# Reordering the first-half loop of a hybrid RG-LRU and attention layer

## What was changed

The order of the first half on every engine is rewritten; the arithmetic stays. Scans of sub-step n - 1 go one by one ahead of the convs of n. Squares and loads of x run one sub-step further ahead: blocks 0 and 1 of n + 2 and blocks 2 and 3 of n + 1 belong to sub-step n. Projections of n are cut up: u and two of k first, then the rest between the gates. They use two banks, and the gates two pairs. Keys of sub-steps 4 to 7 are taken out by ScalarE. GpSimd's pieces keep their number for each sub-step, with roots between them at other places. Blocks of V are reloaded one sub-step later.

```diff
         def gbank(n, i):
-            return i % 4 if n < 8 else P(n) + i % 2
+            return i % 2 if n < 8 else P(n) + i % 2
 
         def evac_by_act(n, kind):
-            return kind in "ugs" or (kind == "v" and n != SMP)
+            return kind in "ugs" or (kind == "v" and n != SMP) or (kind == "k" and n < 8)
...
+                sp_V(sp, 7)
...
+            sp_x(sp, 1, 0)
+            sp_x(sp, 1, 1)
             for n in range(8):
-                for blk in range(4):
-                    sp_x(sp, n + 1, blk)
-                if n >= 4:
-                    sp_V(sp, n)
+                sp_x(sp, n + 1, 2)
+                sp_x(sp, n + 1, 3)
+                if n < 7:
+                    sp_x(sp, n + 2, 0)
+                    sp_x(sp, n + 2, 1)
+                if n >= 5:
+                    sp_V(sp, n - 1)
...
-                deep = 4 if n < 8 else 2
+                deep = 2
...
-                    was, wj = groups(n - 1)[len(groups(n - 1)) - 4 + i]
+                    was, wj = groups(n - 1)[len(groups(n - 1)) - 2 + i]
...
-        def gate_bank(n, x):
-            return (4 if n < 8 else P(n)) + x
+        def gate_bank(n, c, x):
+            return (2 + 2 * (c % 2) if n < 8 else P(n)) + x
 
         def pe_gate(pe, n, c):
             src = s_ucb[:, c, :] if n == SMP else ucb[c % 2]
             NT = tokens(n)[2]
             pe.wait_ge(*act_gates.at(n, "ucb", c))
-            if c > 0:
+            if n < 8:
+                if c >= 2:
+                    pe.wait_ge(*dve_gates.at(n, "w", c - 2))
+                elif n > 0:
+                    pe.wait_ge(*dve_gates.at(n - 1, "w", c + 2))
+                elif c == 0:
+                    pe.wait_ge(*dve_setup.at("bdx"))
+            elif c > 0:
                 pe.wait_ge(*dve_gates.at(n, "w", c - 1))
...
+        def pe_halo(pe, n):
+            pe_groups(pe, n, 0, 6)
+            pe_gate(pe, n, 0)
+            pe_T(pe, n + 1, 0)
+            pe_groups(pe, n, 6, 8)
+            pe_gate(pe, n, 1)
+            pe_T(pe, n + 1, 1)
+            pe_groups(pe, n, 8, 9)
+            pe_gate(pe, n, 2)
+            pe_groups(pe, n, 9, 11)
+            pe_gate(pe, n, 3)
+            pe_groups(pe, n, 11, 12)
+            pe_T(pe, n + 1, 2)
+            pe_T(pe, n + 1, 3)
+
         @block.tensor
         def tensor_program(pe):
             for blk in range(4):
                 pe_T(pe, 0, blk)
-            pe_groups(pe, 0, 0, 99)
             for n in range(8):
-                for c in range(4):
-                    pe_gate(pe, n, c)
-                    pe_T(pe, n + 1, c)
-                pe_groups(pe, n + 1, 0, 99)
+                pe_halo(pe, n)
+            pe_groups(pe, 8, 0, 99)
...
+                elif kind == "k":
+                    act.activation(out=Kr[:, j, n % 5, :], in_=bank(pb), func=AF.Copy).then_inc(*act_proj.on(n, kind, j))
...
         def act_halo(act, n):
+            have = groups(n)
+
+            def out_of(*which):
+                act_groups(act, n, [g for g in which if g in have])
+
+            out_of(("u", 0), ("u", 1), ("u", 2), ("u", 3))
             act_ucb(act, n, 0)
+            out_of(("k", 0), ("k", 1))
+            act_sq_x(act, n + 1, 2)
             act_tanh(act, n, 0)
             act_decay(act, n, 0)
+            act_ucb(act, n, 1)
+            out_of(("k", 2), ("k", 3))
             act_tanh(act, n, 1)
             act_decay(act, n, 1)
+            out_of(("v", 0))
+            act_ucb(act, n, 2)
+            act_sq_x(act, n + 1, 3)
+            act_tanh(act, n, 2)
+            out_of(("v", 1))
+            act_decay(act, n, 2)
             act_ucb(act, n, 3)
+            out_of(("v", 2))
             act_tanh(act, n, 3)
+            out_of(("v", 3))
             act_decay(act, n, 3)
             act.preload_act_table_set("sqrt_and_others")
             for c in range(4):
                 act_root(act, n, c)
             if n < 7:
                 act.preload_act_table_set("exp_and_others")
+                act_sq_x(act, n + 2, 0)
+                act_sq_x(act, n + 2, 1)
             else:
                 act.preload_act_table_set("gelu_apprx_tanh_and_others")
+                act_groups(act, 8, [g for g in groups(8) if evac_by_act(8, g[0])])
...
-            act_groups(act, 0, groups(0))
+            act_sq_x(act, 1, 0)
+            act_sq_x(act, 1, 1)
...
+            if 0 < n < 8:
+                dve.wait_ge(*dve_gates.at(n - 1, "scan", c))
+            elif c == 0:
...
         def dve_halo(dve, n):
+            for c in range(4):
+                if n > 0:
+                    dve_scan(dve, n - 1, c)
+                dve_conv(dve, n, c)
+                if c == 3:
+                    dve_carry(dve, n)
+                    dve_groups(dve, n, groups(n))
+                dve_xnb(dve, n + 1, c)
+                if c > 0:
+                    dve_w(dve, n, c - 1)
             dve_w(dve, n, 3)
+            for blk in range(4):
+                dve_xnT(dve, n + 1, blk)
...
             for n in range(8):
                 dve_halo(dve, n)
+            for c in range(4):
+                dve_scan(dve, 7, c)
+            dve_groups(dve, 8, groups(8))
...
+            pool_x(pool, 1, 0)
+            pool_x(pool, 1, 1)
             i = 0
             for n in range(8):
-                for blk in range(4):
-                    pool_x(pool, n + 1, blk)
+                for part in range(4):
+                    if part in (1, 2):
+                        pool_x(pool, n + 1, part + 1)
+                    if part == 3:
+                        for f in range(3 * n, min(3 * n + 3, NFF)):
+                            pool.dma_start(out=wd_s[:, f // 2, :, f % 2, :].rearrange("h p n -> p h n"),
+                                           in_=w_down[f * 128:(f + 1) * 128, :].rearrange("p (h n) -> p h n", h=2)).then_inc(*wd_out.on(f))
+                        if n >= 4:
+                            pool_stores(pool, n)
+                        if n < 7:
+                            pool_x(pool, n + 2, 0)
+                            pool_x(pool, n + 2, 1)
                     for _ in range(3 if n < 4 else 2):
                         pool_piece(pool, i)
                         i += 1
-                if n + 1 >= 4:
-                    pool_stores(pool, n + 1)
-                for f in range(3 * n, min(3 * n + 3, NFF)):
-                    pool.dma_start(out=wd_s[:, f // 2, :, f % 2, :].rearrange("h p n -> p h n"),
-                                   in_=w_down[f * 128:(f + 1) * 128, :].rearrange("p (h n) -> p h n", h=2)).then_inc(*wd_out.on(f))
+            pool_stores(pool, 8)
```

More of the change, by code:

```diff
@@ L673, in pe_gate @@
                         pe.wait_ge(*dve_proj.at(n, was, wj))
-            pe.matmul(bank(gate_bank(n, 0))[:, 0:NT], lhsT=Wa_bd[:, c, :], rhs=src, start=True, stop=True).then_inc(*pe_gates.on(n, "a", c))
-            pe.matmul(bank(gate_bank(n, 1))[:, 0:NT], lhsT=Wx_bd[:, c, :], rhs=src, start=True, stop=True).then_inc(*pe_gates.on(n, "x", c))
+            pe.matmul(bank(gate_bank(n, c, 0))[:, 0:NT], lhsT=Wa_bd[:, c, :], rhs=src, start=True, stop=True).then_inc(*pe_gates.on(n, "a", c))
+            pe.matmul(bank(gate_bank(n, c, 1))[:, 0:NT], lhsT=Wx_bd[:, c, :], rhs=src, start=True, stop=True).then_inc(*pe_gates.on(n, "x", c))
         def pe_scores(pe, n, g):
@@ L1017, in act_tanh @@
             NT = tokens(n)[2]
-            za, zx = bank(gate_bank(n, 0))[:, 0:NT], bank(gate_bank(n, 1))[:, 0:NT]
+            za, zx = bank(gate_bank(n, c, 0))[:, 0:NT], bank(gate_bank(n, c, 1))[:, 0:NT]
             th = s_rr[:, c, :] if n == SMP else thr[:, c, :]
@@ L1067, in act_halo @@
                 act.preload_act_table_set("exp_and_others")
+                act_sq_x(act, n + 2, 0)
+                act_sq_x(act, n + 2, 1)
             else:
                 act.preload_act_table_set("gelu_apprx_tanh_and_others")
-            act_groups(act, n + 1, groups(n + 1))
+                act_groups(act, 8, [g for g in groups(8) if evac_by_act(8, g[0])])
         def act_out_y(act, n, blk):
@@ L1235, in dve_groups @@
                                         in_=bank(pb).rearrange("p (t r) -> p r t", r=4)).then_inc(*dve_proj.on(n, kind, j))
-                elif kind == "k":
+                elif kind == "k" and not evac_by_act(n, kind):
                     dve.wait_ge(*pe_proj.at(n, kind, j))
@@ L1266, in dve_conv @@
                 taps = [u_of(n)[:, c, j:j + SUB] for j in range(4)]
-            if c == 0:
+            if 0 < n < 8:
+                dve.wait_ge(*dve_gates.at(n - 1, "scan", c))
+            elif c == 0:
                 if n == 0:
@@ L1287, in dve_w @@
             dve.wait_ge(*act_gates.at(n, "i", c))
-            dve.scalar_tensor_tensor(out=w, in0=bank(gate_bank(n, 1))[:, 0:NT], scalar=1.0, in1=w, op0=ALU.add, op1=ALU.mult).then_inc(*dve_gates.on(n, "w", c))
+            dve.scalar_tensor_tensor(out=w, in0=bank(gate_bank(n, c, 1))[:, 0:NT], scalar=1.0, in1=w, op0=ALU.add, op1=ALU.mult).then_inc(*dve_gates.on(n, "w", c))
```

(16 more changed lines are left out.)

8 lines of the change are left out of this document (removed).

## The computation

```python
xn = rmsnorm(x, norm_mix)
u, gate, q, k, v = split(xn @ w_in)              # 512 columns each
uc = causal_depthwise_conv(u, width 4)           # conv
r = sigmoid(block_diag(uc, w_a)); i = sigmoid(block_diag(uc, w_x))
a = exp(-8 * r * softplus(-lam))
h[t] = a[t] * h[t-1] + sqrt(1 - a[t]**2) * (i[t] * uc[t])
y_lru = h * gelu(gate)
y_att = attention(q, k, v)    # windows (128,1), (512,4), (2048,16): up to 2048 keys back
x = x + concat(rmsnorm(y_lru), rmsnorm(y_att)) @ w_out
x = x + swiglu(rmsnorm(x));  y = rmsnorm(x)
```

## The kernel as it stood

| | |
|---|---|
| median of 3 runs | 2614.93 us (2614.01 to 2615.31) |
| the profiled execution | 2613.55 us |
| its span on the slowest core | 2612.0 us (all cores: 2600.1 to 2612.0) |
| busy in the span | TensorE 1931.8 us, VectorE 1197.5, ScalarE 970.4, GpSimd 481.7 |
| first projection of u (sub-step 0) | at 61.70 us |
| first projection of sub-step 8 | at 566.54 us |

### Profiler output for the unedited kernel

The page is one execution under the profiler, slowest core; times in us unless marked ns, Lnnn a source line. Parts: engine busy times, 40 slices in busy tenths (PEclk is TensorE's granted clock), DMA queues, the critical chain, the costliest instruction groups (busy, mean ns, idle before and its releaser), DMA issues.

```text
span 2612.0 us, 39193 instructions; the slowest of 8 cores (2600.1 to 2612.0 us)
## 1 busy us (share of the span) xinstructions
PE 1931.8 (74%) x12525; PEld 967.3 (37%) x12734; DVE 1197.5 (46%) x1839; ACT 970.4 (37%) x1455; POOL 481.7 (18%) x731
## 2 busy tenths in 40 slices
PE   1322444443699899889989989998997998778754
PEld 0111222121444444444444444444444444434432
DVE  1555555544544454445346455535535544532121
ACT  1433433344523543452442354244235334413110
POOL 3335533311110110011012011101101110121200
PEclk9655666666599999999999999999999999988866
DMA  6557657423046246436525624642562463365627
GB/s 122 141 141 189 189 152 216 123 61 101 1 132 185 73 147 194 117 102 187 165 63 179 211 78 142 201 135 90 185 195 61 142 203 110 115 212 146 199 92 222
DMA packets 173295, 373.18 MB, mean 143 GB/s; under 512 B 29382, under 2 KB 35398, under 8 KB 173098
## 3 DMA queue, kind: packets, MB, share of 16 engines
q1 hardware_dynamic: 142666, 282.96, 36.1%
q0 software_dynamic: 30432, 87.71, 12.2%
HBM read 324.79 MB, written 57.32 MB: 146 GB/s over the span
## 4 chain that ended last, share of the span: by engine, by line
PE 58%; DVE 12%; ACT 11%; issue 10%; DMA 3%; POOL 2%; SPq 2%; ACTq 0%; DVEq 0%; POOLq 0%; another core or an unknown queue 0%
PE psum L811 23%; PE psum L653 10%; PE psum L835 8%; PE psum L645 4%; PE psum L761 4%; ACT mem_g L1160 4%; DVE mem_w L1276 3%; PE psum L724 2%; ACT mem_t L1032 2%; PE psum L699 1%; DVE mem_g L1460 1%; DVE mem_g L1345 1%; ACT mem_x L965 1%; DVE mem_w L1306 1%; PE psum L888 1%
## 5 line engine op out<-in xcount | busy, mean ns | idle before, releaser
L811 PE MATMUL psum<-mem_g,mem_r 128*128 128x512 bf16 (+1 forms) x3104 | 627.7, 356 | 25.0 <-DMA mem_r<-wg_s 10.9
L811 PEld LDWEIGHTS psum<-mem_g,mem_r 128*128 128x128 bf16 x3168 | 286.9, 99 | 350.0 <-issue 24.9
L835 PE MATMUL psum<-mem_r,mem_g 128*128 128x512 bf16 (+1 forms) x1365 | 349.6, 396 | 20.7 <-DVE xnT L1219 9.3
L1160 ACT ACTIVATE mem_g<-psum 128x1024 bf16<-128x1024 f32 x224 | 229.3, 1024 | 274.1 <-PE psum L699 207.1
L1432 DVE TENSOR_TENSOR mem_g<-mem_q,psum 128x512 bf16<-128x512 f32 (+1 forms) x198 | 124.6, 629 | 426.7 <-PE psum L811 426.7
L1123 ACT ACTIVATE mem_q<-psum 128x512 f32<-128x512 f32 (+1 forms) x198 | 109.2, 551 | 460.8 <-PE psum L811 437.7
L653 PE MATMUL psum<-xnT,mem_r 128*128 128x512 bf16 (+1 forms) x995 | 205.2, 355 | 13.1 <-DVE mem_q L1232 10.7
L674 PE MATMUL psum<-mem_u,Wa_bd 128*128 128x512 bf16 x57 | 27.0, 473 | 243.5 <-DVE mem_w L1288 213.0
L835 PEld LDWEIGHTS psum<-mem_r,mem_g 128*128 128x128 bf16 (+1 forms) x1452 | 138.3, 101 | 160.1 <-issue 43.8
L724 PE MATMUL psum<-mem_g,mem_kv 128*128 128x128 bf16 x1280 | 109.1, 234 | 64.3 <-DVE mem_g L1460 42.3
L1460 DVE TENSOR_TENSOR mem_g<-mem_g,mxa 128x1024 bf16<-128x1024 bf16 x128 | 97.1, 765 | 122.1 <-ACT mem_g L1160 122.0
(11 more groups left out here) (188 smaller groups left out, 2695.8 us busy)
## 6 DMA issues: line engine op xcount, KB each, us to landing
mem_r<-wg_s SPq DMA_DIRECT2D x198, 256.0 KB, 4.1
mem_r<-wu_s SPq DMA_DIRECT2D x198, 256.0 KB, 4.0
mem_r<-wd_s SPq DMA_DIRECT2D x198, 256.0 KB, 2.7
mem_r<-wi_s SPq DMA_DIRECT2D x160, 256.0 KB, 3.3
mem_x<-xs SPq DMA_DIRECT2D x46, 512.0 KB, 4.4
mem_g<-xs SPq DMA_DIRECT2D x32, 512.0 KB, 5.7
o_y<-mem_g SPq DMA_DIRECT2D x32, 512.0 KB, 3.0
mem_q<-xs SPq DMA_DIRECT2D x18, 512.0 KB, 4.8
```

The source lines that it names most:

```text
L811: m = pe.matmul(bank(b0 + (w == "u"))[:, 0:NT], lhsT=ring[:, slot_of(n, k), kc, :], rhs=xn2T[:, kc, 0:NT], start=(kc == 0), stop=(kc == 7))
L835: m = pe.matmul(bank(Q(n) + blk)[0:bs, :], lhsT=hmid[:, f, blk * bs:(blk + 1) * bs], rhs=wd[:, (f % 2) * 512:(f % 2 + 1) * 512], start=(f ...
L1160: act.activation(out=E[g % 3], in_=bank(P(n), 2), func=AF.Exp, scale=0.125).then_inc(*act_att.on(m, "exp", g))
```

## Measured

New time over old: 0.9516, so faster.

The changed kernel takes 2489.99 us in the median of 4 runs, against 2614.47; the ratio is 0.9516, with a 95% interval of 0.9499 to 0.9533, some 126 us less. (The ratio leaves out one run of 2747.89, in which one half of the chip ran slow, and the last four experiments ran on a chip whose cores 4 to 7 are about 1% slower, so that their sub-steps are read on core 2.) The profiled execution takes 2485.36, with a span of 2483.8: 128 less than that of before, where 142 were forecast.

What follows compares the result with a forecast made beforehand. It took a serial chain of latencies, with VectorE 55% busy, to bound the first half. Sub-steps of 36.9 + 43.7 + 101 + 142 + 39 = 362.6 against 504.84 save 142.2 us, forecasting 2472, range 2438 to 2525.

Steps and rivals of the forecast that it cites:

- The ring: First half: serial chain conv, ucb, tanh, square, root, xnb, w, next gate, four times a sub-step; VectorE waits 164 us for roots.
- The sign that I named: Sub-steps 0, 1 and 7 must fall by 15 us each, otherwise the forecast is wrong about where the chain was cut.
- The second gate pair: First-half gate matmuls: a second pair of banks removes TensorE's wait of 208 us for VectorE's w.
- VectorE's sum: VectorE's scans, convs, xnb and w plus the join set sub-steps 0, 1 and 7: 36.9, 43.7 and 39 us.
- the slower rival: Sub-steps 2 to 6: GpSimd's pieces wait so long for landings that the gain is lost; 2650 us, 3 in 100.
- Pieces and transfers: Sub-steps 2 and 3: transfers at a share of 0.92 take 101 us, over GpSimd's 95.7 and VectorE's 87.4.
- The mis-sized term: Sub-steps 4 to 6: 2 us within their 142 for a load of x waiting behind the burst of wi_s.
- The fourth rival: A late load of x holds ScalarE's square and tanh, 4.3 us in five sub-steps; 2493 us, 10 in 100.
- The second rival: TensorE stays at 1.2 GHz in sub-steps 4 to 7, 39 us more; 2511 us, 17 in 100.
- The rule on the ports: Scans beside GpSimd's pieces: the shared port pair would make one block the other; the sum kept a scan at 1.28 us.
- the third rival: Scans and GpSimd's pieces exclude each other, 4.7 us on four sub-steps and 2 on three; 2497 us, 10 in 100.

Runs made afterwards that it cites:

- the last four experiments: Changed kernel with one block of projections, 0.9528; with keys by VectorE, 0.9499; with four edits together, 0.9271; with those four and wi_s in three parts, 0.9339.

## Review

### Why the prediction was right, and where it missed

*The ring.* Right in kind: with the squares ahead the wait for the root goes (164 to 8.1 us), and undoing that alone gives back 59 of 126 us. Undone singly, the second gate pair is worth 7, cutting up k and v 14, keys on ScalarE 4 or less, the scans' place 0. That is 84; the other 42 show in no single undoing. I take it that these parts stand in for each other, but did not undo two together, so for a third of the gain the cause stays open. The sign that I named, 15 us less in each of 0, 1 and 7, came as 17.0, 14.8 and 23.4: sub-step 1 stands at the edge of it on core 2, and falls by 17.0 in the median of the cores.

*The second gate pair.* The step put the whole wait of 208 us down to the banks. With one pair 66.7 us of it come back at a price of 7: the order had removed the rest.

*VectorE's sum.* Sub-steps 0, 1 and 7: 36.9, 43.7 and 39 forecast, 38.3, 45.7 and 39.0 measured. That 0 and 1 came so near is in part luck: the tanh behind a late load, which the sum had at nothing, adds 2.8 and 5.2 there (0 and 1 fall to 35.5 and 40.5 without), and the rest of the sum was 1.4 and 3.2 too long. Its own addition is off by little: the terms for sub-step 0 give 37.1, not 36.9, and in the slower rival eight pieces ask for a landing of 16.1, not 15.

*Pieces and transfers.* 101 forecast for 2 and 3, 96.7 measured (44.6 and 52.1), but not for the reason in the sum. It took the transfers as the bound, at a share of 0.92; they stood at 0.84 and 0.86, and at up to 1.06 in the burst, so 0.92 was no limit. The bound that I had set beside it, GpSimd's queue of pieces with its landings (95.7), is what binds: in sub-steps 2 and 3 the chain of work that ended last runs through the pieces and their landings. In sub-step 3, as shares of 190 to 242 us:

```profile
by line: DMA wu_s<-mem_r 30.1%; POOL mem_r L1668 20.5%; issue 20.0%; DMA wg_s<-mem_r 12.0%; POOL wu_s L1670 6.6%; POOL mem_r L1644 6.4%; POOL wd_s L1779 3.4%; POOL rstd_x L1608 1.9%; POOL rstd_x L1606 1.5%; POOL wg_s L1670 1.0%; POOLq L1669
```

Both experiments on the pieces bear that out: 2 and 3 take 40.0 and 36.0 without them, and 42.7 each with nine. GpSimd did wait for a square in 2, for 6.1 us, where I had said never. How much of the pieces' price is their queue, and how much VectorE's longer instructions, was not taken apart.

*The mis-sized term* is "2 for the burst of wi_s behind which a load of x waits". It was 22: 65.0 us in sub-step 6, and 42.6 with the writes elsewhere. I had the landing in view (10.5 us) and not SP's own time for 20 issues, which held the next load for 11 us before it could start; the load then took 16 us to land, for the 7.2 of the earlier trace rows. The pieces have their part in it: without them the same burst leaves sub-step 6 at 45.3, some 8 above 5. The fourth rival, a late load that holds ScalarE, had this mechanism, and I spread its price over five sub-steps; the 2490 measured lies 3 us from its 2493 and 18 from my 2472. Sub-steps 4 to 6 were to take 142 and took 156; all others together are within 1 us of the forecast, with errors in them that cancel.

*The clock.* The second rival is out: the granted clock in 4 to 7 is 0.78, 0.87, 0.76 and 0.92 against 0.68 and 0.66, where 1 stands for 2.4 GHz. With one block in the new order it is 0.73, 0.74, 0.70 and 0.74, so most of the rise comes from the cutting up. The matmuls gained little by it: TensorE is busy 122.7 us for 546 of them in 4 to 7, and was 119.9 for 536.

*The rule on the ports.* My sum had the scan at 1.28 us; it is 1.72 in the mean in sub-steps 2 to 4, and 1.28 again with the pieces moved away. The Trainium skill (SBUF — State Buffer, section SBUF: two separate sides) says that a VectorE instruction with two SBUF inputs and a GpSimd instruction that reads SBUF lock each other out of the shared port pair, and that the one which starts first holds it to its end. The trace agrees that one holds up the other, but not always on which: at 200.16 the scan begins 0.4 us ahead of the piece by the recorded starts and is still the one that gets longer, by 1.32 us. The price is 12 x 0.44 = 5.3 us of VectorE's time, and in 2 and 3 none of it lies on the chain that ended last, so it hardly shows in the total; the 25 us of the third rival did not come.

### What to carry to other kernels

When a stage gets shorter, look down every queue that its loads share: a burst of writes that was hidden in a long stage can hold one load, and everything behind the instruction that waits for it. On an engine that runs in order, try work that waits for a transfer behind the latency-bound work: here that was worth 13 us, and part of the wait came back elsewhere. A part that costs little when it is undone alone need not be worth nothing, as another part may cover for it; only undoing both together tells.

### What the runs showed of the hardware that I had not expected

SP took 26.7 us to issue the 20 writes of wi_s, 1.33 us each, for 17.1 in the kernel before, 15.6 in sub-step 7 and 13.8 with the pieces moved away. The share of the transfers was 0.98 to 1.06 during each of these, so the share alone does not tell how long the queue is held.

A scan of 1.28 us took 2.60 with a piece of 1.12 beside it that began after it.

And seven writes at a time cost more than twenty at once (339.8 for 324.8 us in the first half): a burst in full transfers cost nothing where nothing waited for what stood behind it, and sub-steps 6 and 7 were 8 and 12 us longer where it stood ahead of writes that a piece waited for.
